# Down-projection tiles moved one chunk later in the feed-forward stage of an eight-core encoder layer

## The edit

The down tiles of a block begin one chunk later: the first chunk of a block runs none of its predecessor's tiles but the last ones of the block before that, and every chunk uses the same places. Chunk 4 has no tile now; chunks 5 to 12 have the first block's; chunk 43 has two, where it had none. `FIRST_PLACES` is gone. The first two `last_w` tiles change places, and so do their loads: weights 0 are loaded after m3 of chunk 42, weights 1 when all down tiles are done, in chunk 43.

```diff
 DOWN_PLACES = (0, 2, 4, 5, 3)
-FIRST_PLACES = (2, 3, 4, 5, 5)
@@ _down_plan
     for b in range(1, len(BLOCKS)):
         c0, size = BLOCKS[b]
-        counts = [4] * size if b < len(BLOCKS) - 1 else [5, 5, 5, 5, 5, 5, 2, 0]
+        counts = [4] * size if b < len(BLOCKS) - 1 else [5, 5, 5, 5, 5, 5, 2]
         for i, count in enumerate(counts):
-            for place in sorted((DOWN_PLACES if i else FIRST_PLACES)[:count]):
-                plan[c0 + i].append((place, n))
+            for place in sorted(DOWN_PLACES[:count]):
+                plan[c0 + 1 + i].append((place, n))
                 n += 1
@@ the arena
-        last_w = [at(R_SLOT + off, 8192, BF16, "p (j c) -> p j c", c=512) for off in (8192, 32768, 40960, 0)]
+        last_w = [at(R_SLOT + off, 8192, BF16, "p (j c) -> p j c", c=512) for off in (32768, 8192, 40960, 0)]
@@ gpsimd, the loads
-                if c + 2 == NCH:
+                if c + 1 == NCH:
                     e.wait_ge(s_dn, N_DOWN)
-                    last_load(0)
+                    last_load(1)
                 e.wait_ge(s_m, product_value(c, "m3"))
                 e.wait_ge(s_tp, 2 * c)
                 if c + 2 < NCH:
                     up_load(c + 2)
                 else:
-                    last_load(c + 3 - NCH)
+                    last_load(0 if c + 2 == NCH else 2)
```

## The program it belongs to

```
# x (4, 2048, 2048) float32; D_FF = 5632
h = x + mix(rmsnorm(x, norm1_g)) @ w_out        # attention + Fourier groups, unchanged
u2 = rmsnorm(h, norm2_g)
up = u2 @ w_up                                  # (B, S, 2*D_FF)
up = depthwise_conv_centred(up, conv_w, conv_b) # 3 taps over the positions
gate, val = up[..., :D_FF], up[..., D_FF:]
h = h + (silu(gate) * val) @ w_down
return rmsnorm(h, final_g)
```

## Baseline

| | |
|---|---|
| time, median of 3 runs | 1477.11 us (1476.91 to 1477.38) |
| the profiled execution's own time | 1473.28 us |
| its span, slowest core (core 4) | 1471.7 us |
| spans of the eight cores | 1462.4 to 1471.7 us |
| TensorE matmuls busy (PE) | 1391.2 us, 95% |
| VectorE busy (DVE) | 1025.8 us, 70% |
| ScalarE busy (ACT) | 531.4 us, 36% |
| chain that ended last | PE 76%, DVE 10%, DMA 6%, issue 4% |
| of it line 1002 (products) and line 1018 (down tiles) | 32% and 17% |

### Profiler output for the unedited kernel

How to read it: one execution, slowest core, us unless ns; L and a number is a source line. 1 busy time by engine, 2 the same in 40 slices (tenths; PEclk the granted TensorE clock), 3 DMA queues, 4 the chain that set the end, 5 groups by cost and what they waited for, 6 DMA issues and landing times.

```text
span 1471.7 us, 29170 instructions; the slowest of 8 cores (1462.4 to 1471.7 us)
## 1 busy us (share of the span) xinstructions
PE 1391.2 (95%) x10835; PEld 948.9 (64%) x10835; DVE 1025.8 (70%) x1680; ACT 531.4 (36%) x980; POOL 97.9 (7%) x149
## 2 busy tenths in 40 slices
PE   5899999999999997899989999999999999999996
PEld 2344444576678666777767777677767776666745
DVE  2167467545554468888887777788777777777877
ACT  3267450588872222222222222222222222222244
POOL 1111120000000000000000000000000000000000
PEclk9999999999999999999999999999999999999998
DMA  9986214304128301344443444444434444434436
GB/s 221 179 194 198 64 33 91 58 2 115 31 82 171 66 15 30 59 79 92 75 87 73 75 75 81 87 87 87 87 69 75 75 84 86 87 62 83 86 63 224
DMA packets 45484, 131.99 MB, mean 90 GB/s; under 512 B 4641, under 2 KB 13858, under 8 KB 45218
## 3 DMA queue, kind: packets, MB, share of 16 engines
q0 software_dynamic: 25200, 90.45, 33.8%
q1 hardware_dynamic: 19858, 38.63, 8.4%
q10 hardware_dynamic: 288, 1.05, 0.4%
HBM read 212.16 MB, written 8.39 MB: 150 GB/s over the span
## 4 chain that ended last, share of the span: by engine, by line
PE 76%; DVE 10%; DMA 6%; issue 4%; ACT 2%; DVEq 0%; POOL 0%; ACTq 0%; SPq 0%; POOLq 0%
PE psum L1002 32%; PE psum L1018 17%; PE psum L630 8%; PE psum L960 5%; PE psum L717 4%; PE psum L697 3%; PE psum L1069 3%; DMA arena<-xT_own 3%; DMA arena<-win 2%; PE psum L886 2%; DVE arena L1729 2%; DMA arena<-rope 1%; DVE arena L1732 1%; PE psum L755 1%; DVE arena L1672 1%
## 5 line engine op out<-in xcount | busy, mean ns | idle before, releaser
L1002 PE MATMUL psum<-arena 128*128 128x258 bf16 x4816 | 571.6, 275 | 15.6 <-DVE arena L1773 11.6
L1002 PEld LDWEIGHTS psum<-arena 128*128 128x128 bf16 x4816 | 471.4, 98 | 124.5 <-issue 21.6
L1018 PE MATMUL psum<-arena 128*128 128x512 bf16 x1152 | 276.0, 380 | 13.0 <-DVE arena L1739 10.8
L1323 ACT ACTIVATE arena<-arena 128x512 f32<-128x512 f32 x129 | 104.9, 813 | 460.3 <-DVE arena L1781 228.1
L630 PE MATMUL psum<-arena 128*128 128x512 bf16 (+1 forms) x864 | 192.5, 379 | 1.7 <-DMA arena<-win 1.7
L1018 PEld LDWEIGHTS psum<-arena 128*128 128x128 bf16 x1152 | 112.2, 98 | 118.5 <-issue 16.2
L630 PEld LDWEIGHTS psum<-arena 128*128 128x128 bf16 (+1 forms) x864 | 81.8, 97 | 95.3 <-issue 2.1
L1255 ACT ACTIVATE arena<-psum 128x1024 bf16<-128x1024 f32 x128 | 129.3, 1023 | 20.9 <-PE psum L697 14.9
L1746 DVE TENSOR_TENSOR arena<-psum,arena 128x512 f32<-128x512 f32 x160 | 109.6, 685 | 26.0 <-PE psum L1018 25.7
L1729 DVE SCALAR_TENSOR_TENSOR arena<-arena 128x512 f32<-128x512 f32 x129 | 96.1, 745 | 35.9 <-ACT arena L1323 35.9
L1732 DVE SCALAR_TENSOR_TENSOR arena<-arena 128x512 f32<-128x512 f32 x129 | 96.9, 751 | 14.5 <-DVE arena L1729 1.4
(11 more groups left out here) (168 smaller groups left out, 1380.4 us busy)
## 6 DMA issues: line engine op xcount, KB each, us to landing
arena<-wup POOLq DMA_DIRECT2D x44, 1024.0 KB, 7.6
arena<-wdn POOLq DMA_DIRECT2D x32, 512.0 KB, 8.7
arena<-xT_nat SPq DMA_DIRECT2D x16, 513.0 KB, 11.0
arena<-win POOLq DMA_DIRECT2D x4, 2048.0 KB, 23.2
arena<-xT_oth SPq DMA_DIRECT2D x16, 512.0 KB, 4.9
arena<-wout POOLq DMA_DIRECT2D x4, 2048.0 KB, 21.6
arena<-xT_own SPq DMA_DIRECT2D x14, 513.0 KB, 10.1
arena<-rope SPq DMA_DIRECT2D x34, 128.0 KB, 4.5
```

The lines of the kernel that those rows point to most:

```text
L1002: m = e.matmul(group(g)[:, h, :], weights[:, k, :], tokens[:, k, 256 * h:256 * h + 258], start=first and k == 0, stop=last and k == 7, ski ...
L1018: m = e.matmul(ps(6 + n % 2), w[:, j, c0:c0 + 128], actT[:, act_slot(cbase + j), t0:t0 + 512], start=j == 0, stop=j == nch - 1)
L1323: e.activation(quad_dst(quad), quad_src(c, quad)[:, :, 1:257], AF.Identity, bias=cb[:, ch:ch + 1], scale=cw[:, 3 * ch + 1:3 * ch + 2]).the ...
```

## Forecast, written ahead of the run

TensorE was taken to set the pace, its idle time being what was left to win. Terms: -10.8 - 2.95 - 2.2 - 2.17 + 2.0 + 1.5 = -14.6 us, so 1462.5 us, range 1458 to 1469.

## On the chip

The kernel now needs 1.1% less time.

| | before | after |
|---|---|---|
| time, median | 1477.01 us (1476.0 to 1477.38, 4 runs) | 1460.14 us (1459.47 to 1460.47, 4 runs) |
| ratio, 95% interval | | 0.9886 (0.9869 to 0.9903) |
| the profiled execution's own time | 1473.28 us | 1459.47 us |
| its spans, eight cores | 1462.4 to 1471.7 us | 1451.1 to 1457.9 us |
| first product to first last-block matmul, median of the eight cores | 823.1 us | 809.5 us |

The change takes 16.9 us off the median; the interval is 14.3 to 19.3 us. Some executions of a kernel are 2 to 11% slower, with a lower granted clock on one die or on both; all medians and ratios in this document are of the other executions. In the code after, every line number is lower by one: the products are line 1001, the down tiles 1017, the last loop 1068, and the waits on lines 1738, 1745 and 1772 answer to 1739, 1746 and 1773.

The account below looks back on a forecast made before the run.

Parts of the forecast that it names:

- The five waits at the block starts go: First down tile of each block no longer waits for the previous chunk's last gate-times-value product: -10.8 us.
- The wait of 2.2 us behind the doubled last place goes: Last block's first chunk: two tiles at place 5 made a later tile wait; regular places remove it, -2.2 us.
- Chunk 43's tiles cover its wait: Chunk 43, before without tiles, gets two, which cover its wait for VectorE's sum: -2.17 us.
- Chunk 4 gets an empty chunk's wait: Chunk 4 loses its tiles: about +2.0 us of waiting, perhaps a slow stretch behind it, estimated at +1.5 us.
- A slow stretch of 2.95 us at the second block's start goes: Slow tile and product behind the longest block-start wait return to usual times, if idle time caused it: -2.95 us.
- The swapped weights cost nothing: Last loop: weights 1 are first needed after four tiles, long after chunk 43's second down tile; no cost.
- The strongest way to be slower: VectorE's added boundary and chunk 43 work brings waits back, last loop 2 us late: about 1485 us; slower: 0.03.

Follow-up runs that it names:

- end part alone: Kernel before with only the last block's tiles spread 5, 5, 5, 5, 4, 4, 2, 2 and the last weights' slots and loads exchanged: 1473.99 us, ratio 0.9979.

## Looking back

### Why the prediction was right, and what its sum missed

The main cause of the gain: at the start of each of the five blocks TensorE stood still until VectorE caught up, 10.8 to 12.6 us on each core in five waits, and with the tiles one chunk later all five are gone. With two tiles put into the last chunk and no shift the kernel took 1473.99 us; with the shift added, in the old places, 1464.98 us. The forecast was 1462.5 us (1458 to 1469), the measured median is 1460.14 us: direction and range held, and 16.9 us were gained where 14.6 us were forecast.

The terms, one by one, with the medians of the eight cores' traces. A slow stretch is a few us behind a wait in which the matmuls take up to twice their usual time; its cost is what they take beyond the usual.

- **The five waits at the block starts go, -10.8 us.** Right: 11.2 us before, none after. The reason given was incomplete. The prediction said that a block's first tile begins before its activations end (at place 2 or 3 by its words; by the code it is place 2 at every block start); but with the first tiles put behind m5 in the same chunk, so that they have their activations, and no shift, the waits moved to m5: the waits for its sum rose from about 11 to about 18 us on each core, and the kernel took 1473.05 us against 1477.4 us, which is within the noise (ratio 0.9937 to 1.0009). What was missing at a block start was work that TensorE can do at once while VectorE makes m5's sum. Moved one chunk later, a tile is such work: even in the old places, behind 64 matmuls in a row, it started at once, and the kernel took 1464.98 us. With tiles of eight matmuls (1.7 us) m5 waited 0.17 us or not at all; with the first block's tiles of four matmuls (0.9 us) it still waited 1.3 us.
- **The wait of 2.2 us behind the doubled last place goes.** Right. With the tiles shifted but the old places kept, this wait was back at 2.2 us on every core, and the stage was 3.2 us longer (812.7 against 809.5 us); on four of eight cores a slow stretch of about 1.7 us stood behind it.
- **Chunk 43's tiles cover its wait, -2.17 us.** The mechanism was right; the size fits two of the eight cores, among them the one whose rows were read. In the traces of the other six a slow stretch stood behind this wait, 64 matmuls in 8.95 us instead of 7.31 us. Of these 1.64 us the last loop gives 0.64 us back, since its own wait is then 1.0 us rather than 0.35 us: 3.2 us are saved there, not 2.17 us. Filling chunk 43 alone gave 3.4 us in the medians, and its interval, 1.3 to 5.0 us, holds both sizes.
- **Chunk 4 gets an empty chunk's wait, +2.0 us, and perhaps a slow stretch, +1.5 us.** The wait came, 1.8 to 2.2 us, and chunk 5 added one of 0.8 to 1.1 us that was not in the sum. The slow stretch was counted as new, but it was not: before the change six of the eight cores had one in chunk 4, behind the first tile's wait, and after it six have one there. Lost to slow stretches in the whole stage, on the median core, were some 5.7 us before and 4.3 us after (each run of matmuls against its usual 0.114 us per product matmul and 0.217 us per tile matmul): the change took slow stretches away on balance.
- **A slow stretch of 2.95 us at the second block's start goes.** Gone, but it had been on only three of the eight cores, core 4 among them, the slowest and the one that was read. It counts as far as the slowest core has it. That this term and the one before it, -2.95 + 1.5 us, add up to the 1.4 us measured on the median core is luck: neither is what happened there.
- **The swapped weights cost nothing.** Right: the last loop has no wait for a load, and its one wait for VectorE is 0.99 us.
- **The strongest way to be slower**, VectorE falling behind through the additions it now makes at the block starts and in chunk 43, did not come: the waits for m5's sum rose by some 1.8 us on balance on the median core: chunk 4 brought 1.8 to 2.2 us, chunk 5 0.8 to 1.1 us and chunk 12 0.6 us, chunk 43's 2.17 us went, and the rest is what differs from core to core in the first chunks.

One slip of name: the prediction and the text ahead of it say that m2 waits for its sum. By the order of the products and the row's count of 64 matmuls left in chunk 43 (m5, m2, m3, m4) it is m5. No term of the sum changes by it.

The terms as measured, -11.2 - 2.2 + 1.8 - 1.4 = -13.0 us, come near the stage's -13.6 us, and the profiled executions differ by 1473.28 - 1459.47 = 13.8 us. The medians differ by 16.9 us, because the profiled execution of before was 3.7 us quicker than its median, and that of after only 0.7 us. A part of that may lie in the slow stretch at the second block's start: three of eight cores had it in that execution, but 13 of 16 in the profiles of the two other kernels that still wait there. That was counted, not tested, and which wait brings on a slow stretch stays open.

### What to carry to other kernels

When an engine with work in a fixed order waits for data at a stage's edge, ask what it could have done meanwhile, not only whether the waiting instruction is too early: here, issuing it later in the same chunk handed 7 of 11 us to the next one. Work whose inputs are a whole step old is the filler to put there, spread evenly and reaching into the last step; it must last as long as the gap it fills (1.7 us of it left 0.17 us of waiting or none, 0.9 us left 1.3 us), and the empty step at the start cost a wait of 2 us here. Read such a wait on all cores: what stands behind it can differ from core to core, and the slowest core sets the time.

### What the runs showed of the hardware

TensorE's clock fell after some waits of 2.2 to 3.5 us and not behind others of the same length. The granted clock in windows around the second block's start, kernel before, first core 4, then core 1, which had just stood still for 3.08 us. It is the third figure from the end; ahead of it stand the window, its length and the busy time, of TensorE's matmuls in the first row and of five engines in the second:

```profile
768.90:774.00 5.10, 5.08 (x16) 0.50 0.00 0
```

```profile
767.90:773.00 5.10, 5.02 (x31) 3.06 (x32) 2.42 (x4) 0.31 (x1) 0.00 (x0) 1.00 0.10 17
```

0.50 is the lower level, 1.2 GHz, and 1.00 the upper, 2.4 GHz. The Trainium skill, "TensorE: Matmul & The Clock Gate", Part 1 ("The HAM clock gate"), names these two states and says that the engine's recent activity sets them; the rows show both levels. In chunk 43 of the same kernel the granted clock over 9.0 us was 0.81 on core 1, where the 64 matmuls took 8.95 us, and over 7.3 us 1.00 on core 4, where they took 7.31 us, each behind the same wait of 2.17 us. Cores out of eight with a slow stretch behind each wait:

| kernel | start of the second block (wait 2.3 to 3.5 us) | chunk 43 (2.2 us) | after the doubled place (2.2 to 2.5 us) |
|---|---|---|---|
| before | 3 | 6 | 0 |
| first tiles behind m5 | 7 | 4 | 4 |
| end part alone | 6 | no wait | 1 |
| shift, old places | no wait | no wait | 4 |
| after | no wait | no wait | no wait |

Where the wait is gone, no core shows the stretch at that spot. One cost 1.4 to 2.9 us, up to as much again as the wait itself.
